# A ninth home for expert weights, and a router stage in fewer steps, partly moved among the sample batches

### What is the reference?

```python
def residual_tail(x, mix, mk, mv, p):
    x = x + mix
    x = x + cross_attend(rmsnorm(x, p['g_x']), mk, mv, p)
    h = rmsnorm(x, p['g_ffn'])
    B, T, D = h.shape
    return x + moe(h.reshape(B * T, D), p).reshape(B, T, D)

def moe(h, p):
    logits = (h @ p['w_router']).astype(jnp.float32) + p['b_router'].astype(jnp.float32)
    top_val, top_idx = lax.top_k(logits, TOP_K)
    gate_w = jax.nn.softmax(top_val, axis=-1)
    ...
    def expert_block(args):
        xblk, e = args
        gu = xblk @ p['w_gu'][e] + p['b_gu'][e]
        gate = jnp.minimum(gu[..., :EXPERT_FF], SWIGLU_LIMIT)
        up = jnp.clip(gu[..., EXPERT_FF:], -SWIGLU_LIMIT, SWIGLU_LIMIT)
        glu = gate * jax.nn.sigmoid(gate * SWIGLU_ALPHA)
        return ((up + 1.0) * glu) @ p['w_down'][e] + p['b_down'][e]
    ...
```

### What does the change do?

- A ninth home, made of the probability buffer `probTs` and the normalized rows `hT`, which now lie behind the ring in one allocation; the block's temporaries move elsewhere, and `up`, the product and the hidden values share one buffer. The phases of the expert loop go by three instead of four.
- Up to the cross-attention the ring keeps eight slots; from the weights `w_o_fox` on it has six, and the sample memory four. Expert 0's tiles are issued earlier, among the loads of the stream. Expert 1 now always has the second turn, so two of its tiles are issued before the table is there, and a third when the gates are scaled.
- The root and the bf16 parts (high, middle, low) of the first token tiles are made among the sample batches, the rest within block 0, which is taken out of VectorE's loop.
- Ranks and first rows of tiles 0 and 1 go ahead of the last logits. The table is made in fewer steps: two steps that don't need each other go together, one wait behind them. The first selector is fixed (expert 0), and the table's product comes after the rows are turned.

```diff
-NHOME = 8
+NSEATS = 6
+NHOME = 9
...
-    put("to_middle", np.tile(np.where(e > 0, NE / 2 - 1.5 + e / 64 - e, 0).astype(np.float32), (P, 1)))
+    put("to_middle", np.tile(np.where(e > 1, NE / 2 - 1.5 + e / 64 - e, 0).astype(np.float32), (P, 1)))
...
-        big = sb("ring", [P, 16 * SLOT])[:, :]
+        big = sb("ring", [P, 17 * SLOT + KD * TOK])[:, :]
         ring = big[:, 0:12 * SLOT].rearrange("p (s n) -> p s n", n=SLOT)
         rest = big[:, 12 * SLOT:16 * SLOT]
+        probTs = big[:, 16 * SLOT:17 * SLOT]
+        hTf = big[:, 17 * SLOT:17 * SLOT + KD * TOK]
...
+        gS, uS = con[:, _gf:_gf + 512], con[:, _gf + 512:_gf + D]
+        tS = hid = uS
+        sS = fkf[:, 0:512]
...
-            if b == 2:
-                for j in range(2):
+            if b in (2, 4):
+                for j in (b // 2 - 1,):
...
+        NARROW = place[("w_o_fox", 0)]
+        KEPT = {("xo", j): 4 + j for j in range(2)}
+        seat, before_it, lodger = {}, {}, {}
+        turn = 0
+        for key, _ in stream:
+            if place[key] < NARROW:
+                seat[key] = (place[key] - NARROW) % NRING
+            elif key in KEPT:
+                seat[key] = KEPT[key]
+            elif key[0] != "cm":
+                seat[key] = (place[key] - NARROW) % NSEATS
+            else:
+                seat[key] = (turn + 2) % 4
+                turn += 1
+            before_it[key] = lodger.get(seat[key])
+            lodger[seat[key]] = key
...
-        HOME_AT = [SLOT * n for n in (2, 4, 6, 0, 8, 10, 14, 12)]
+        HOME_SLOTS = [(6, 7), (9, 10), (12, 13), (2, 3), (14, 15), (8, 11), (0, 1), (4, 5), (16, 17)]
...
-            turn_x3(2)
-            logits(2)
-
             rank = open_bank(pe, "rank")
-            pe.wait_ge(sums_ready, 2)
-            for t in range(NT):
+            gate, up, turned, aTp, yp, rows = (psum[(groups["rank"] + i) % 8] for i in (1, 2, 3, 4, 5, 6))
+
+            def rank_products(t):
                 pe.wait_ge(masks_ready, t + 1)
                 mm(rank[:, NE * t:NE * t + NE], before, chosen[:, t, :], t == 0, True)
                 for later in range(t + 1, NT):
                     mm(rank[:, NE * later:NE * later + NE], all_ones, chosen[:, t, :], False, False)
-                i = mm(rank[:, 96:128], all_ones, chosen[:, t, :], False, t == NT - 1)
-            done(i, "rank")
-
-            for key in list(groups)[-8:-1]:
-                pe.wait_ge(free(key), count(key))
-
-            gate, up, turned, aTp, yp, rows = (psum[(groups["rank"] + i) % 8] for i in (1, 2, 3, 4, 5, 6))
+                return mm(rank[:, 96:128], all_ones, chosen[:, t, :], False, t == NT - 1)
+
+            def first_rows(t):
+                pe.wait_ge(pick_ready, t + 1)
+                for half in range(2):
+                    i = mm(rows[CAP * half:CAP * half + CAP, :], pick0[:, t, :], xr[:, t, 512 * half:512 * half + 512],
+                           t == 0, t == NT - 1)
+                return i
+
+            pe.wait_ge(sums_ready, 2)
+            rank_products(0)
+            rank_products(1).then_inc(rank_begun, 1)
+            turn_x3(2)
+            first_rows(0)
+            logits(2)
+            first_rows(1)
+            done(rank_products(2), "rank")
...
-            pe.wait_ge(pick_ready, 1)
-            for t in range(NT):
-                for half in range(2):
-                    i = mm(rows[CAP * half:CAP * half + CAP, :], pick0[:, t, :], xr[:, t, 512 * half:512 * half + 512],
-                           t == 0, t == NT - 1)
-            i.then_inc(rows_full, 1)
+            first_rows(2).then_inc(rows_full, 1)
+            pe.wait_ge(rows_copied, 1)
+            turn_rows()
             pe.wait_ge(diag_ready, 8)
             mm(yp[:, 0:256], ones[0:NE, :], table, True, True).then_inc(table_full, 1)
-            pe.wait_ge(rows_copied, 1)
-            turn_rows()
             pe.wait_ge(rank_used, 1)
...
+            w_gu = d["w_gu"][0].rearrange("e (c p j) n -> e c p j n", p=P, j=2)
+            w_down = d["w_down"][0].rearrange("e (c p s j) n -> e c p s j n", p=P, s=2, j=2)
+
+            def load_tile(expert, turn, c):
+                src = w_gu[expert, c, :, :, :] if c < 4 else w_down[expert, c - 4, :, :, :, :]
+                sp.dma_start(expert_tile(turn, c), src).then_inc(home_loaded[home(turn, c)], 16)
+
+            def used(key):
+                g = last_group[key]
+                sp.wait_ge(bank_full[g % 8], g // 8 + 1)
+
+            def reached(key):
+                sp.wait_ge(full(key), count(key))
+
+            for key, parts in stream:
+                if place[key] == NARROW + NSEATS:
+                    used(stream[NARROW - 1][0])
+                    used(stream[NARROW - 2][0])
+                    load_tile(0, 0, 0)
+                if key == ("cm", 2):
+                    reached(("xT", NT - 1, 1))
+                    load_tile(0, 0, 1)
+                if key == ("cm", 4):
+                    used(("xv", 1))
+                    load_tile(0, 0, 2)
+                if before_it[key]:
+                    used(before_it[key])
                 for dst, src in parts:
                     sp.dma_start(dst(slot(key)), src).then_inc(ring_loaded[slot(key)], 16)
-            w_gu = d["w_gu"][0].rearrange("e (c p j) n -> e c p j n", p=P, j=2)
-            w_down = d["w_down"][0].rearrange("e (c p j) n -> e c p j n", p=P, j=4)
-
-            def load_tile(expert, turn, c):
-                src = w_gu[expert, c, :, :, :] if c < 4 else w_down[expert, c - 4, :, :, :]
-                sp.dma_start(expert_tile(turn, c), src).then_inc(home_loaded[home(turn, c)], 16)
 
             def expert_at(turn):
                 return sp.value_load(order_i[0:1, bass.ds(turn, 1)], min_val=0, max_val=NE - 1)
 
-            for c in range(4):
-                if c == 3:
-                    sp.wait_ge(bias_moved, 96)
-                    sp.wait_ge(full(("cT", NB - 1)), count(("cT", NB - 1)))
-                    for half in range(2):
-                        load_tile(0, 0, 4 + half)
-                for n in range(2):
-                    g = last_group[stream[NPRE - NRING + (2 * c + 2 + n) % NRING][0]]
-                    sp.wait_ge(bank_full[g % 8], g // 8 + 1)
-                load_tile(0, 0, c)
-
-            sp.wait_ge(table_ready, 1)
-            second = sp.value_load(order_i[0:1, 1:2], min_val=0, max_val=NE - 1)
-            sp.wait_ge(fv_written, 32)
+            used(("cm", 4))
+            used(("cm", 5))
+            load_tile(0, 0, 3)
+            reached(("cS", NB - 1))
             sp.wait_ge(mk_written, 32)
-            sp.wait_ge(full(("lg", 2)), count(("lg", 2)))
-            load_tile(second, 1, 0)
-            sp.wait_ge(x_mid, NT)
-            sp.wait_ge(x_low, NT)
-            load_tile(second, 1, 1)
+            load_tile(0, 0, 4)
+            reached(("cT", NB - 1))
+            load_tile(0, 0, 5)
+            used(("cm", 6))
+            used(("cm", 7))
+            load_tile(1, 1, 0)
+            for j in range(2):
+                used(("xo", j))
+            load_tile(1, 1, 1)
+            sp.wait_ge(gates_scaled, 1)
+            load_tile(1, 1, 2)
 
             def load_six(turn, phase, last=False):
 
                 e = expert_at(turn)
                 blocks = sp.value_load(begin_i[0:1, bass.ds(turn, 1)], min_val=1, max_val=NBLK)
-                for c in range(2, NTILE):
-                    sp.wait_ge(gu_used[c - 2], blocks)
-                    load_tile(e, phase, c)
-                if not last:
+                for c in range(3):
+                    sp.wait_ge(gu_used[c], blocks)
+                    load_tile(e, phase, 3 + c)
+                if last:
+                    sp.wait_ge(gu_used[3], blocks)
+                    sp.dma_start(gfin, bc(d["g_final"].unsqueeze(0), [P, D])).then_inc(gfin_loaded, 16)
+                else:
                     e = expert_at(turn + 1)
-                    for c in range(2):
-                        sp.wait_ge(down_used[c], blocks)
+                    for c, done in enumerate((gu_used[3], down_used[0], down_used[1])):
+                        sp.wait_ge(done, blocks)
                         load_tile(e, phase + 1, c)
 
-            with sp.Fori(0, 7) as four:
-                for phase in range(1, 5):
-                    load_six(four * 4 + phase, phase)
-            for turn in range(29, NE):
-                load_six(turn, turn, turn == NE - 1)
+            with sp.Fori(0, 10) as three:
+                for phase in range(1, 4):
+                    load_six(three * 3 + phase, phase)
+            load_six(NE - 1, NE - 1, True)
...
+                v.scalar_tensor_tensor(rest_of[t], xr[:, t, :], rstd[:, 2 * NT + 2 + t:2 * NT + 3 + t], x3_high[t], ALU.mult, ALU.subtract)\
+                    .then_inc(x_rest, 1)
 
             def low_part(t):
                 dve.wait_ge(x_mid, t + 1)
                 for half in range(2):
                     o = slice(512 * half, 512 * half + 512)
```

(141 more changed lines are left out.)

94 lines of the change are left out of this document (32 added, 62 removed).

### Where does the old version spend its time?

One profiled execution on the slowest core, in us unless ns is written; L12 is line 12 of the kernel. 1 busy time (PEld: TensorE's weight loads), 2 busy tenths in 40 slices (PEclk: granted clock), 3 DMA queues, 4 the chain that ended last, 5 costly groups with the idle time before them and its releaser, 6 DMA issues.

```text
span 1490.5 us, 21884 instructions
## 1 busy us (share of the span) xinstructions
PE 1442.8 (97%) x8238; PEld 715.5 (48%) x8239; DVE 555.4 (37%) x1257; ACT 306.9 (21%) x674; POOL 46.0 (3%) x58
## 2 busy tenths in 40 slices
PE   8999999999999989999999999999999999999996
PEld 6877777656886633333333333333333333333332
DVE  4266552013132473434334333333434334334234
ACT  1145654110013431111111111111111111111112
POOL 0010000330000000000000000000000000000000
PEclk9999999999999979999999999999999999999998
DMA  9423786832432589999999999999999999999994
GB/s 290 136 70 113 148 250 217 276 97 85 155 113 72 198 317 428 428 428 429 429 429 428 428 429 429 428 397 418 429 428 429 429 429 429 429 428 429 429 428 193
DMA packets 81998, 483.48 MB, mean 324 GB/s; under 512 B 16080, under 2 KB 45040, under 8 KB 55328
## 3 DMA queue, kind: packets, MB, share of 16 engines
q1 hardware_dynamic: 67760, 471.78, 77.9%
q0 software_dynamic: 3168, 9.11, 2.7%
q10 hardware_dynamic: 11024, 1.96, 0.8%
HBM read 475.16 MB, written 4.65 MB: 322 GB/s over the span
## 4 chain that ended last, share of the span: by engine, by line
PE 79%; DMA 18%; DVE 1%; ACT 1%; issue 1%; SPq 0%; DVEq 0%; ACTq 0%
PE bank L533 74%; DMA ring<-in_w_gu 16%; DMA ring<-in_cache_fox_k 1%; PE bank L1286 1%; PE bank L1206 1%; PE bank L701 1%; DMA ring<-in_w_in 1%; PE bank L1069 0%; PE bank L807 0%; PE bank L712 0%; PE bank L916 0%; PE bank L547 0%; DVE xr L2020 0%; PE bank L1139 0%; PE bank L1087 0%
## 5 line engine op out<-in xcount | busy, mean ns | idle before, releaser
L533 PE MATMUL bank<-ring,hT 128*64 128x512 f32 (+3 forms) x3648 | 807.9, 564 | 15.1 <-DMA ring<-in_w_gu 14.0
L533 PEld LDWEIGHTS bank<-ring,hT 128*64 128x64 f32 (+1 forms) x3648 | 302.6, 144 | 436.0 <-issue 387.4
L1978 DVE SCALAR_TENSOR_TENSOR xr<-bank,probTs,xr 128x512 f32<-128x512 f32 x198 | 139.3, 745 | 231.2 <-PE bank L533 231.2
L533 PE MATMUL bank<-hT,ring 128*128 128x384 f32 x384 | 124.7, 486 | 1.0 <-ACT ring L2230 1.0
L2015 DVE TENSOR_TENSOR mlaT<-bank,foxT 128x512 f32<-128x512 f32 x33 | 22.8, 692 | 224.5 <-ACT foxT L2384 224.5
L2378 ACT ACTIVATE probTs<-hT 128x512 f32<-128x512 f32 x33 | 20.8, 629 | 412.6 <-DVE hT L1997 412.6
L533 PEld LDWEIGHTS bank<-hT,ring 128*128 128x128 f32 x384 | 72.7, 190 | 50.9 <-issue 1.2
L533 PE MATMUL bank<-ring 128*128 128x256 f32 (+7 forms) x434 | 86.4, 399 | 2.0 <-DMA ring<-in_w_in 2.0
L533 PE MATMUL bank<-foxT 64*128 64x512 bf16 x600 | 82.1, 379 | 0.8 <-ACT foxT L2384 0.8
L533 PEld LDWEIGHTS bank<-ring 128*128 128x128 f32 (+3 forms) x434 | 61.7, 173 | 15.6 <-issue 5.3
L2384 ACT CAST foxT<-bank 128x512 bf16<-128x512 f32 x33 | 19.3, 586 | 215.7 <-PE bank L533 215.7
(11 more groups left out here) (336 smaller groups left out, 1260.9 us busy)
## 6 DMA issues: line engine op xcount, KB each, us to landing
ring<-in_w_gu SPq DMA_DIRECT2D x128, 2048.0 KB, 24.2
ring<-in_w_down SPq DMA_DIRECT2D x64, 2048.0 KB, 26.6
ring<-in_w_in SPq DMA_DIRECT2D x14, 1024.0 KB, 8.7
ring<-in_cache_fox_k SPq DMA_DIRECT2D x8, 1024.0 KB, 8.0
ring<-in_cache_fox_v SPq DMA_DIRECT2D x8, 1024.0 KB, 8.9
ring<-in_cache_mla_ckv SPq DMA_DIRECT2D x8, 512.0 KB, 4.8
ring<-in_w_out SPq DMA_DIRECT2D x4, 1024.0 KB, 5.2
ring<-in_cache_mem_k SPq DMA_DIRECT2D x8, 512.0 KB, 3.3
```

What stands on the lines that cost most here:

```text
L533: return pe.matmul(o, l, r, start=start, stop=stop, skip_group_check=True)
L1978: v.scalar_tensor_tensor(x, sums[i % 2][:, :], gate_e[:, i // 2, e], x, ALU.mult, ALU.add).then_inc(shares_added, 1)
```

### How fast was the old version?

| | before |
|---|---|
| time, median of 3 | 1490.24 us (1489.88 to 1490.48) |
| the profiled execution | 1492.38 us, span 1490.5 us |
| PE busy (matmuls) | 1442.8 us, 97% |
| PE weight loads | 715.5 us, 48% |
| VectorE busy | 555.4 us, 37% |
| ScalarE busy | 306.9 us, 21% |
| HBM read, written | 475.16 MB, 4.65 MB |
| mean granted TensorE clock | 0.988 |

### What was expected?

Expert stage bound by weight stream and TensorE, nearly equal, the stream setting the end by little. 1490.2 - 13.1 (two tiles, dip) - 1 (router stage) + 1 (new waits) = 1477 us, between 1471 and 1484.

### Faster or slower?

The edit saved 0.63% of the run time.

| | before | after |
|---|---|---|
| time, median | 1490.24 us | 1482.33 us |
| ratio, 95% interval | | 0.9937 [0.9925, 0.995] |
| span of the profiled execution | 1490.5 us | 1480.4 us |
| mean granted TensorE clock | 0.988 | 0.992 |
| PE waits for weights, expert stage | 14.0 us in 27 | 8.3 us in 15 |

The kernel is faster by 0.63%, 9.4 us by the ratio and 7.9 us by the medians. One of the five executions after took 4801.69 us; it counts in the median and not in the ratio, and without it the median is 1481.2 us. The kernel was run once more beside two of the experiments: 1481.01 us, ratio 0.9944 [0.9927, 0.996].

A forecast was written before the change was run, and what follows sets the result against it.

The forecast's parts named there:

- Two limits nearly equal, TensorE a cap: Expert stage: weight stream and TensorE nearly equal, 29.3 us an expert against blocks 27.9 us apart; TensorE caps the stream's gain.
- the cap of 14.0 us of waits: Expert stage: TensorE's 27 waits for weights, 14.0 us in sum, are all it can give back.
- Two tiles, 9.8 us: Start of the expert stream: eight tiles instead of six loaded early take two tiles, 9.8 us, out behind the table.
- The dip, 3.3 us: Stream at the expert with two blocks, 900 to 1100 us: a ninth home should cover the dip to 421 GB/s, 3.3 us.
- The stream gets 1 us of the router stage: Router stage: of block 0's earlier start, the wait-bound weight stream gets about 1 us.
- Same stream, same rate: Expert weight stream: one 2,097 kB tile in 4.89 us at 428 to 429 GB/s; no change of rate was forecast.
- Block 0 starts 1.5 us earlier: Router stage: eight of twelve first-row products run earlier, but the table's steps end last; block 0 starts 1.5 us earlier, not 3.6.
- New waits in the sample batches, 1 us: Cross-attention batches: loads sharing four slots and the queue with expert tiles may cost 1 us in new waits.
- the strongest way to the other side: Eight sample batches: late memory loads, about 2 us a batch, and TensorE's falling clock eat the gain, 1495 us; slower: 0.05.

### Why the time fell by 0.63%, and by less than was forecast

**The main cause.** The forecast was 1477 us, 13.1 us less; measured are 9.4 us by the ratio. The stream of expert weights sets the end of the kernel before and after, and the change takes 7.8 us out of the expert stage because two more 2 MB tiles (8 for 6) are in place or under way before the stream's first wait, and because the ninth home keeps the stream going at the expert with two blocks. With the two tiles of expert 1 held back until the gates are scaled, and all else of the change in place, the kernel took 1491.04 us, 1.0001 of the time before (0.999 to 1.0011). With the two tiles early but only eight homes in use it took 1490.59 us, 0.9994 (0.9985 to 1.0004). In these two forms either part alone gives nothing that can be measured; the time falls only with both. What each part gives is real but is used up: the change also lets the first tile that has to wait go out 3 us nearer to block 0, and the stream runs 0.2% slower, both told below.

**Two limits nearly equal, TensorE a cap: half right.** The stream was rightly called the limit. But the cap of 14.0 us of waits was never reached: TensorE still waits 8.3 us for weights, 15 times, where it was 14.0 us in 27, and 5.0 of them fall between 1300 and 1460 us. Nor are the recorded waits all that can be given back: they fell by 5.7 us, the stage by 7.8. The stage less its waits is 878.6 us before and 876.5 after, which is some 0.17 us beside each wait (an estimate, 2.1 us over 12 waits).

**Two tiles, 9.8 us: right, and near the size.** The forecast took two tiles of 4.9 us off the stream. Holding the pair back made the stage 8.4 us longer (893.2 for 884.8 us), and the kernel about 9 us.

**The dip, 3.3 us: right.** The forecast had a ninth home cover the dip in the stream at the expert with two blocks. Between 1000 and 1020 us the stream ran at 362 GB/s before and runs at 428 now; with eight homes in use it fell to 350 again. The columns are the length of the stretch and the busy time of PE, PEld, DVE, ACT and POOL, each with its instructions, then the granted clock, the DMA share and GB/s. The trace before:

```profile
1000.00:1020.00 20.00, 20.00 (x115) 7.27 (x112) 8.86 (x15) 3.27 (x5) 0.00 (x0) 1.00 0.89 362
```

and after:

```profile
1000.00:1020.00 20.00, 20.00 (x118) 7.65 (x118) 8.39 (x14) 2.28 (x4) 0.00 (x0) 1.00 1.01 428
```

The kernel's homes are full while TensorE spends a second block on the same weights; with nine homes the stream has still one to fill.

**The stream gets 1 us of the router stage: this step failed.** The forecast let the stream have 1 us of the shorter router stage, so that the ninth tile would go out about 1 us sooner than the next tile did before. Before, the next tile went out 0.95 us after VectorE began block 0's rows (549.74 and 548.79 us). After, it goes out 3.85 us after that (550.37 and 546.52 us), since the gates are scaled behind the rows on VectorE and the tile's home holds their inputs. So it goes out 0.6 us later instead of 1 us sooner. Counted from the first sigmoid it goes out 3.0 us later (15.4 for 18.4 us ahead of it), and that takes 3.0 of the 13.1 us of two tiles and dip back from the stage.

It would have been no better with the home free in time. With the router's small tensors elsewhere and the ninth tile out with the last logits, the kernel took 1482.56 us: the tenth tile then waits for the first weights that block 0 gives back, the stream stands still from about 548 to 557 us instead of 543 to 551 us, and the stage is 1.2 us shorter. A tile in stock is worth its 4.9 us only less the pause that follows it. In the kernel before the same shows: one tile of expert 1 early, and nothing else but the fixed second turn that it needs, left 1489.88 us, 0.9999 of the time before, as the next tile waited all the same for the low parts of the tokens.

**Same stream, same rate: a term that was left out.** The forecast counted every tile at 4.89 us, before and after. Over the same 380 us without a pause the stream moved 0.2% less after. Packets and bytes from 1060 to 1440 us, before:

```profile
DMA packets 11186, 162.83 MB, mean 428 GB/s; under 512 B 1248, under 2 KB 1248, under 8 KB 1248
```

and after:

```profile
DMA packets 12304, 162.49 MB, mean 428 GB/s; under 512 B 1234, under 2 KB 1234, under 8 KB 1234
```

(162.83 - 162.49) / 162.83 of the 902 us that 184 tiles take is 1.9 us. The difference repeats: the other traces with the new layout have 162.52 or 162.53 MB in this stretch (1.7 us), the other one with the old layout 162.83 MB. There are 10% more packets for the same bytes. One home of the nine is made of two slots that don't touch, so its rows of 16 KB must land in two pieces. The packets of these traces show what that costs: one of 16 KB took 615 ns before and after, and one of 8 KB, which in this stretch only the new layout has, 314 ns. Two of them take 628 ns, 2% more than one of 16 KB; for one tile in nine that is 0.23%, enough for the loss of 0.2%. No run with the ninth home in one piece was made.

Together, for the stage: 13.1 forecast, less 3.0 and 1.9, is 8.2 us, against 7.8 measured. For the span, in which the earlier start counts as well: 13.1, less 0.6 and 1.9, is 10.6 us, against 10.1.

**Block 0 starts 1.5 us earlier: it does start earlier, by how much hangs on the clock.** The first sigmoid comes 2.4 us earlier (568.2 to 565.8 us), but a second trace of the same kernel has it at 563.3 us, so the start is better counted from work that both kernels share. The last eight products of cross-attention for the second token tile start at 506.77 us before and at 507.59 and 505.13 us in the two traces after. From there to the first sigmoid it is 61.4 us before and 58.2 us in both traces after: 3.2 us less. Part of it is TensorE's clock. The last sixteen products of cross-attention, before and after:

```profile
524.56 10.08 PE L533 MATMUL bank<-ring,fkT 128*128 128x512 f32 x16 [0.30 <-ACT fkT L2307]
```

```profile
525.55 8.73 PE L557 MATMUL bank<-ring,fkT 128*128 128x512 f32 x16 [0.82 <-ACT fkT L2400]
```

These are the same products, at a mean clock of 0.66 and 0.89 from 520 to 535 us. In three kernels that are as after up to here, the one with expert 1's pair held back among them, they took 9.93 to 10.18 us, nearly as long as before, and the way to the first sigmoid is 60.3 to 60.4 us. So with these products at the old speed the change brings some 1 us (an estimate: 61.4 less 60.3 or 60.4). With twelve steps of VectorE, 1.8 us, put ahead of the table, that way is 61.1 us, with the products at 10.13 us, 0.7 to 0.8 us more, and the time rose from 1481.01 to 1484.07 us (1.3 us by the ratios) while the stage kept its length. So the start counts, and a delay in the router stage passes on in part.

**New waits in the sample batches, 1 us: did not come.** The forecast added 1 us for loads that now share fewer slots and the queue with expert tiles. From the issue of the first cached keys (62.87 us before, 63.59 after) to the same eight products it takes 443.9 us before and 444.0 us after, and from there to the last sixteen 17.8 and 18.0 us. This also answers the strongest way to the other side, memory loads that come late behind expert tiles in one queue and end at 1495 us: no wait of TensorE for a memory load shows in that stretch, after as before.

The Trainium skill, on the page "DMA: Bandwidth & Descriptors", section "Anatomy of one DMA — SWDGE (gpsimd) path", gives the cost of a transfer issued from GpSimd as about 2.0 us fixed plus its bytes at 436 GB/s. By that rate a tile would take 4.8 us, an estimate from that page. The tiles here are issued by SyncE, and the trace agrees on the rate within 2%, with 428 GB/s and 4.9 us. On the way from the issue to the data the trace shows the following: the first packet of the tile issued at 550.37 us starts at 551.35 us and ends at 552.34 us, 2.0 us after the issue.

### What carries over to other kernels?

When a weight stream sets the end, write down when the first tile goes out that has to wait, and how many are left behind it; a tile loaded ahead, one more buffer and a shorter stage before it are all worth what they do to that sum, and each alone may do nothing. Check what the next tile after the prefetched ones waits for: here, behind the ninth, it is the first release of block 0, and a tenth tile could not have gone out ahead of it. Before crediting a start that came earlier, trace the same kernel twice, and count from an instruction that both kernels share.

### What did the runs show that was not expected?

The kernel after has its first sigmoid at 565.8 us in one execution and at 563.3 us in another, and the difference is there after 35 us. The columns are again the length of the stretch, PE, PEld, DVE, ACT, POOL, clock, DMA share and GB/s. First the execution with 565.8 us, with the issue of one weight load:

```profile
10.00:15.00 5.00, 3.16 (x12) 2.42 (x11) 4.76 (x14) 0.00 (x0) 0.00 (x0) 0.84 1.15 324
15.00:20.00 5.00, 5.00 (x21) 4.25 (x20) 1.24 (x4) 0.00 (x0) 0.00 (x0) 0.82 1.25 291
```

```profile
35.47 0.37 SPq L1399 DMA_DIRECT2D ring<-in_w_uq  x1
```

then the one with 563.3 us:

```profile
10.00:15.00 5.00, 4.03 (x19) 3.25 (x18) 4.76 (x14) 0.00 (x0) 0.00 (x0) 1.00 1.16 322
15.00:20.00 5.00, 5.00 (x25) 4.41 (x24) 1.80 (x5) 0.00 (x0) 0.00 (x0) 1.00 1.25 291
```

```profile
33.03 0.37 SPq L1399 DMA_DIRECT2D ring<-in_w_uq  x1
```

The means lie between TensorE's two levels, 1.2 and 2.4 GHz. A clock of 0.84 and 0.82 over 5 us each is 1.7 us of work at full speed, and TensorE waited for its first weights 1.8 us instead of 1.0 and began on them 0.7 us later (12.10 and 11.37 us); together that is the 2.4 us between the two loads. From there on the two executions stay 2.4 to 2.5 us apart, up to the ninth tile (550.37 and 547.85 us). Of the eight traces of the kernels here two have a mean clock of 1.00 over the first 25 us (the second one after, and the kernel before with one tile early) and six 0.93; no run shows what decides.

The router stage moves by the clock as well. In the kernel with expert 1's pair held back, whose work on TensorE is the same up to there, the sixteen products that took 8.73 us after took this long, at a mean clock of 0.77 from 520 to 535 us:

```profile
525.20 9.96 PE L557 MATMUL bank<-ring,fkT 128*128 128x512 f32 x16 [0.69 <-ACT fkT L2400]
```

The Trainium skill, on the page "Advanced Engine Details and Errata", section "Clock Domains", states that the array clock of Trainium2 is gated to 1.2 GHz when idle; the trace agrees so far that the low clock shows around the waits of the router stage (0.59 from 545 to 550 us, where TensorE was busy 2.76 of 5 us) and not in the expert stage from 700 to 1100 and from 1300 to 1460 us, where the mean is 1.00. Eleven executions of the kernel before, taken beside the last experiments, spread over 1489.55 to 1492.45 us at mean clocks of 0.992 to 0.988, which is more than the 1 us that the stream was to get from the router stage.
